# A decoder layer on one core: one column group taken earlier in the first pass, nine split matmuls, a second pass in another order

### What does this kernel compute?

```
z = x @ w_in + b_in                       # 1024 x 8192: pool, lru, b, c, h and three gate groups, 1024 columns each
y_pool = multiscale_pool(z_pool) ...      # trailing means, then a 256x256 product per group
y_lru  = rg_lru(z_lru) @ lru_w_out        # conv4, sigmoid gates r and i (ri), exp, tanh, sqrt, scan
y_conv = (z_b * conv3(z_c * z_h)) @ sconv_w_out
merged = gate0 * y_pool + gate1 * y_lru + gate2 * y_conv
x = LN(a * x + merged @ w_mix_out)        # then cross attention, then SwiGLU, each with its LayerNorm
```

### Which lines change?

In the first of the four passes group b is taken right behind lru: the order of the pass is `lru0 lru1 b0 b1 pool0 pool1 P1 P5 P6 P2 P7 pool_w ri P4 P3` (`A_ORDER_0`). Its result goes to banks 6 and 7, ACT copies it to `act32[:, 6:8]` in SBUF (`keep_b_of_first`) and `conv_out(0, l)` reads it there. The queues of ACT and DVE for the first pass are written out anew (`first_pass` in each). SP issues the loads of b0 and b1 ahead of those of h and c, behind waits for the low parts of lru0 and lru1. In the second pass ACT takes the high part of P6 and `keep_a` of P1 ahead of the second `conv_first`, and DVE the low part of P6 ahead of the second `conv_taps`. In nine P1 products (four in stage A, two in B, three in F) the first triple becomes `mm3_halves`: its middle matmul of 256 columns is issued as two of 128 columns with the same weights, one matmul and one weight load more.

```diff
     A_ORDER = "lru0 lru1 pool0 pool1 P1 P5 P6 P2 P7 pool_w ri b0 P4 b1 P3".split()
+    A_ORDER_0 = "lru0 lru1 b0 b1 pool0 pool1 P1 P5 P6 P2 P7 pool_w ri P4 P3".split()
     A_BODY, G_BODY = len(A_ORDER), 4
     A_ITERS = GROUPS
     B_SET, B_SETS, B_OUTS = 7, 6, 16
@@ -268,6 +269,7 @@
         p_hi = signal("p_hi", 2)
         x_first = signal("x_first")
...
 
+        def a_order(i):
+            return A_ORDER if i else A_ORDER_0
+
         def w_at(phase, s):
 
             n = FIRST[phase] + s
             if 2 <= n < B0:
...
             a_load(quarter(2), "pool", 0, 0, a_in[2])
             a_load(quarter(3), "pool", 0, 1, a_in[3])
+            sp.wait_ge(w_lo.sem, a_low(0, "lru0"))
+            a_load(quarter(0), "b", 0, 0, a_in[0])
+            sp.wait_ge(w_lo.sem, a_low(0, "lru1"))
+            a_load(quarter(1), "b", 0, 1, a_in[1])
             a_load(wx[:, W21], "h", 0, 0, a_in[4 + W21])
             a_load(wx[:, W22], "h", 0, 1, a_in[4 + W22])
             a_load(wx[:, W11], "c", 0, 0, a_in[4 + W11])
             a_load(wx[:, W12], "c", 0, 1, a_in[4 + W12])
             for i in range(A_ITERS):
                 final = i == A_ITERS - 1
-                sp.wait_ge(w_lo.sem, a_low(i, "lru0"))
-                a_load(quarter(0), "b", i, 0, a_in[0])
-                sp.wait_ge(w_lo.sem, a_low(i, "lru1"))
-                a_load(quarter(1), "b", i, 1, a_in[1])
+                if i:
...
@@ -846,6 +856,15 @@
                 nc.tensor.matmul(dst, st, mv_lo_part, start=False, stop=False, skip_group_check=shared)
                 return nc.tensor.matmul(dst, st_lo_part, mv_, start=False, stop=stop, skip_group_check=shared)
 
+            def mm3_halves(dst, st, st_lo_part, mv_, mv_lo_part, start):
+
+                nc.tensor.matmul(dst, st, mv_, start=start, stop=False, skip_group_check=True)
+                for half in range(2):
+                    part = slice(128 * half, 128 * half + 128)
+                    nc.tensor.matmul(dst[:, part], st, mv_lo_part[:, part], start=False, stop=False,
+                                     skip_group_check=True)
+                return nc.tensor.matmul(dst, st_lo_part, mv_, start=False, stop=False, skip_group_check=True)
+
...
@@ -944,6 +963,10 @@
                     half_tokens("A", 0, low, 0, {(0, 0): lambda: turn_x(TT - 1)})
                     pe.wait_ge(xt_lo.sem, xt_lo.done(2 * TT - 1))
                     half_tokens("A", 0, low, 1, {(1, 0): turn_par})
+                    pe.wait_ge(x_first.sem, x_first.done(2 * TT - 1))
+                    pe.wait_ge(par_done.sem, par_done.done(0))
+                    half_unit(0, "b0", mid)
+                    half_unit(0, "b1", mid)
                 else:
...
-                product("A", a_step(i, "P1"), A_CHAIN, x_part(0, 0), True)
+                product("A", a_step(i, "P1"), A_CHAIN, x_part(0, 0), True, halves=True)
...
-                    pe.wait_ge(par_done.sem, par_done.done(0))
+                    pe.wait_ge(b_kept.sem, b_kept.done(1))
...
                 pe.wait_ge(ypool.sem, ypool.done(j1))
-                half_unit(i, "b0", low)
+                if i:
+                    half_unit(i, "b0", low)
                 pe.wait_ge(a_chain.sem, a_chain.done(6 * i + 5))
                 if i == 0:
                     pe.wait_ge(bt_lo.sem, bt_lo.done(3))
                 product("A", a_step(i, "P4"), A_CHAIN, BT4, False)
-                half_unit(i, "b1", low)
+                if i:
+                    half_unit(i, "b1", low)
                 pe.wait_ge(ac_sum.sem, ac_sum.done(3 * i + 1))
                 product("A", a_step(i, "P3"), A_D, x_part(1, 1), False)
...
+            def product(phase, n, bank, x_part_, fresh, halves=False):
...
+                        if halves and l == 0 and k == 0:
+                            mm3_halves(ps[:, bank, 0:256], h_[:, k, 0:P], l_[:, k, 0:P], mh[:, k, :], ml[:, k, :], fresh)
+                            continue
...
-                product("B", b_step(s, "P1"), ba_bank(s), x_part(0, 0), True)
+                product("B", b_step(s, "P1"), ba_bank(s), x_part(0, 0), True, halves=s in (1, 3))
...
-                product("F", f_step(s, "P1"), a_bank(s), x_blocks[0, 0], True)
...
-            a_high(0, "pool0")
+            a_high(0, "b0")
+            a_high(0, "b1")
...
+            def keep_b_of_first():
+                act.wait_ge(weights_used.sem, a_used(0, "b1"))
+                for l in range(2):
+                    nc.scalar.activation(act32[:, 6 + l, :], ps[:, m_bank(0) + l, :], ACT.Copy).then_inc(b_kept.sem, 1)
+
+            def first_pass():
+                bt_high(0, BT1, TF11)
+                a_high(0, "pool0")
+                conv_first(0, 0)
+                conv_first(0, 1)
+                bt_high(1, BT2, TF22)
+                a_high(0, "pool1")
+                a_high(0, "P1")
+                v_high(0, 0)
+                keep_b_of_first()
+                a_high(0, "P5")
+                bt_high(2, BT3, TF12)
+                v_high(0, 1)
+                bt_high(3, BT4, TF21)
+                act.wait_ge(soft_step.sem, soft_step.done(1))
+                nc.scalar.activation(soft[:, 2, :], soft[:, 1, :], ACT.Exp).then_inc(soft_exp.sem, 1)
+                a_high(0, "P6")
+                for l in range(2):
+                    pool_in(0, l)
+                a_high(0, "P2")
+                keep_a(0, "P1", o[:, 0, :], B_C)
+                a_high(0, "P7")
+                p_high(0, 0)
+                p_high(0, 1)
+                a_high(0, "pool_w")
+                keep_a(0, "P6", o[:, 1, :], B_C)
+                a_high(0, "ri")
+                a_high(0, "P4")
+                act.wait_ge(ac_sum.sem, ac_sum.done(0))
+                keep_a(0, "P7", o[:, 0, :], B_H)
+                a_high(0, "P3")
+                pool_out(0)
+                a_high(1, "lru0")
+                gate_sigmoids(0)
+                a_high(1, "lru1")
+                gate_exps(0)
+                gate_roots(0)
+                a_high(1, "pool0")
...
+            for i in range(1, A_ITERS):
                 a_high(i, "pool1")
-                if i:
-                    out_first(i - 1)
-                else:
-                    bt_high(0, BT1, TF11)
+                out_first(i - 1)
                 a_high(i, "P1")
-                if i == 0:
-                    bt_high(1, BT2, TF22)
                 a_high(i, "P5")
                 conv_first(i, 0)
-                if i:
-                    conv_first(i, 1)
-                    v_high(i, 0)
+                if i == 1:
                     a_high(i, "P6")
-                    v_high(i, 1)
-                    for l in range(2):
-                        pool_in(i, l)
-                    a_high(i, "P2")
                     act.wait_ge(cnv_kept, 16 * i)
                     keep_a(i, "P1", o[:, 0, :], B_C)
-                else:
+                conv_first(i, 1)
+                v_high(i, 0)
+                if i > 1:
                     a_high(i, "P6")
-                    conv_first(i, 1)
-                    v_high(i, 0)
-                    a_high(i, "P2")
+                v_high(i, 1)
+                for l in range(2):
+                    pool_in(i, l)
+                a_high(i, "P2")
+                if i > 1:
+                    act.wait_ge(cnv_kept, 16 * i)
                     keep_a(i, "P1", o[:, 0, :], B_C)
...
+                if i == 0:
+                    dve.wait_ge(b_kept.sem, b_kept.done(l))
                 nc.vector.scalar_tensor_tensor(out=o[:, l, :] if i < A_ITERS - 1 else cnv_f[:, j, :],
-                                               in0=ps[:, l_bank(i) + l, :], scalar=par[:, B_B, j:j + 1],
+                                               in0=ps[:, l_bank(i) + l, :] if i else act32[:, 6 + l, :],
+                                               scalar=par[:, B_B, j:j + 1],
...
+            def first_pass():
+                bt_1()
+                a_low_part(0, "b0")
+                params()
+                a_low_part(0, "b1")
+                bt_3()
+                bt_2()
+                bt_low(0, BT1, TF11)
+                a_low_part(0, "pool0")
+                bt_4()
+                conv_taps(0, 0)
+                bt_low(1, BT2, TF22)
+                conv_taps(0, 1)
+                a_low_part(0, "pool1")
+                a_sum_1(0)
+                a_sum_3(0)
+                a_low_part(0, "P1")
+                a_sum_2(0)
+                rates()
+                v_low(0, 0)
+                bt_low(2, BT3, TF12)
+                v_low(0, 1)
+                a_low_part(0, "P5")
+                bt_low(3, BT4, TF21)
+                a_low_part(0, "P6")
+                pool_tile(0, 0)
+                a_low_part(0, "P2")
+                a_sum_4(0)
+                pool_tile(0, 1)
+                a_low_part(0, "P7")
+                pool_low(0, 0)
+                pool_low(0, 1)
+                a_low_part(0, "pool_w")
+                a_low_part(0, "ri")
+                c_first(0)
```

(101 more changed lines are left out.)

11 lines of the change are left out of this document (5 added, 6 removed).

### What does the profiler show before the change?

One profiled execution on the slowest core, in us unless ns is written; L12 is line 12 of the kernel. 1 busy time (PEld: TensorE's weight loads), 2 busy tenths in 40 slices (PEclk: granted clock), 3 DMA queues, 4 the chain that ended last, 5 costly groups with the idle time before them and its releaser, 6 DMA issues.

```text
span 1006.1 us, 15698 instructions
## 1 busy us (share of the span) xinstructions
PE 991.6 (99%) x6460; PEld 903.4 (90%) x6460; DVE 719.5 (72%) x909; ACT 503.5 (50%) x710; POOL 9.9 (1%) x22
## 2 busy tenths in 40 slices
PE   8999999999999999999999999999999999999997
PEld 8988889898999998888899998889999999988885
DVE  6979798796998885455675554589988888743336
ACT  6673846657575573123454443366554554623232
POOL 1000000000000000000000000000000000000000
PEclk9999999999999999999999999999999999999999
DMA  8243434315333344235163331223434332433212
GB/s 294 66 134 117 148 105 126 126 43 191 118 108 110 99 153 147 66 123 209 43 210 126 126 102 67 84 69 109 139 103 125 100 113 84 141 114 123 83 42 84
DMA packets 92165, 117.46 MB, mean 117 GB/s; under 512 B 3244, under 2 KB 82240, under 8 KB 92096
## 3 DMA queue, kind: packets, MB, share of 16 engines
q1 hardware_dynamic: 89328, 106.97, 32.6%
q0 software_dynamic: 2624, 9.47, 2.8%
q10 hardware_dynamic: 144, 0.05, 0.0%
HBM read 111.23 MB, written 5.24 MB: 116 GB/s over the span
## 4 chain that ended last, share of the span: by engine, by line
PE 87%; DVE 6%; ACT 4%; issue 2%; DMA 0%; DVEq 0%; POOL 0%; ACTq 0%; POOLq 0%
PE ps L845 28%; PE ps L846 28%; PE ps L847 28%; PE ps L874 1%; DVE wl L1981 1%; ACT wh L1410 1%; DVE o L2169 1%; ACT wh L1466 0%; DVE v L2031 0%; DVE wl L2182 0%; DMA raw<-in_w_in 0%; PE ps L1162 0%; PE ps L886 0%; ACT gates L1614 0%; ACT L1450 0%
## 5 line engine op out<-in xcount | busy, mean ns | idle before, releaser
L845 PE MATMUL ps<-xT_h,wh 128*128 128x256 f32 (+1 forms) x512 | 170.6, 333 | 0.4 <-DVE wl L1981 0.4
L846 PE MATMUL ps<-xT_l,wh 128*128 128x256 f32 (+1 forms) x512 | 169.8, 332 | 0.0
L847 PE MATMUL ps<-xT_h,wl 128*128 128x256 f32 (+1 forms) x512 | 169.7, 332 | 0.0
L1905 DVE TENSOR_TENSOR wl<-raw,wh 128x1024 fp32r<-128x1024 f32 x66 | 80.3, 1223 | 112.7 <-ACT wh L1354 112.7
L1354 ACT ACTIVATE wh<-raw 128x1024 fp32r<-128x1024 f32 x66 | 69.4, 1062 | 148.4 <-PE ps L847 136.2
L2182 DVE TENSOR_TENSOR wl<-raw,wh 128x1024 fp32r<-128x1024 f32 x72 | 87.5, 1223 | 54.3 <-ACT wh L1466 54.1
L1466 ACT ACTIVATE wh<-raw 128x1024 fp32r<-128x1024 f32 x72 | 75.5, 1058 | 96.7 <-PE ps L847 65.7
L845 PE MATMUL ps<-wh,st_h 128*128 128x512 f32 x304 | 118.8, 391 | 0.0
L847 PE MATMUL ps<-wh,st_l 128*128 128x512 f32 x304 | 118.3, 389 | 0.0
L846 PE MATMUL ps<-wl,st_h 128*128 128x512 f32 x304 | 118.3, 389 | 0.0
L845 PEld LDWEIGHTS ps<-xT_h,wh 128*128 128x128 f32 x512 | 96.2, 188 | 10.3 <-issue 0.8
(11 more groups left out here) (298 smaller groups left out, 2372.5 us busy)
## 6 DMA issues: line engine op xcount, KB each, us to landing
raw<-in_w_in SPq DMA_DIRECT2D x42, 512.0 KB, 3.8
raw<-in_ffn_w_down SPq DMA_DIRECT2D x11, 1024.0 KB, 4.9
raw<-in_ffn_w_gate SPq DMA_DIRECT2D x20, 512.0 KB, 4.1
wx<-in_w_in SPq DMA_DIRECT2D x16, 512.0 KB, 4.6
gb<-in_ffn_w_up SPq DMA_DIRECT2D x10, 512.0 KB, 3.9
raw<-in_ffn_w_up SPq DMA_DIRECT2D x10, 512.0 KB, 4.3
raw<-in_lru_w_out SPq DMA_DIRECT2D x8, 512.0 KB, 3.5
raw<-in_sconv_w_out SPq DMA_DIRECT2D x8, 512.0 KB, 3.4
```

The source lines that it names most:

```text
L845: nc.tensor.matmul(dst, st, mv_, start=start, stop=False, skip_group_check=shared)
L846: nc.tensor.matmul(dst, st, mv_lo_part, start=False, stop=False, skip_group_check=shared)
L847: return nc.tensor.matmul(dst, st_lo_part, mv_, start=False, stop=stop, skip_group_check=shared)
L1905: nc.vector.tensor_tensor(w_slot(wl, phase, s, size), src, w_slot(wh, phase, s, size).bitcast(F32), ALU.subtract).then_inc(w_lo.sem, 1)
```

### How fast was the old version?

| | us |
|---|---|
| median of three runs | 1006.19 |
| the three runs | 1005.30, 1006.19, 1012.96 |
| the profiled execution, time | 1007.92 |
| the profiled execution, span | 1006.1 |
| PE busy | 991.6 (99% of the span) |
| DVE busy | 719.5 (72%) |
| ACT busy | 503.5 (50%) |

### What did the forecast say?

PE was taken as the bound, by its matmul spacing and waits. Breaks of 13.2 instead of 4.1 us (+9.1) less 3.8 from spacing gave +5.3: profiled 1013.2, median 1.7 lower, 1011.5 us; range 1001 to 1019.

### What happened to the run time?

New time over old: 1.010, so slower.

| | before | after |
|---|---|---|
| median (runs) | 1005.8 us (1005.3 to 1013.0, 4) | 1018.3 us (1018.0 to 1018.7, 4) |
| ratio after / before | | 1.010, 95% interval 1.006 to 1.014 |
| profiled execution | 1007.9 us, span 1006.1 | 1018.5 us, span 1016.7 |
| A: start of stage B's first product | 249.31 | 261.94 |
| B: end | 374.56 | 384.23 |

The changed kernel is slower by 12.5 us in the medians and 10.6 in the spans. It is 12.6 late when stage A ends, wins 3.0 in stage B, loses 0.9 up to the end of F and nothing behind it. The forecast was 1011.5, with a range of 1001 to 1019.

A forecast was written before the change was run, and what follows sets the result against it.

The forecast's parts named there:

- the forecast's own case: Whole kernel: breaks as summed and split matmuls that work, 1007 to 1015 us, chance 0.37.
- P5, first pass: Stage A: PE waits for DVE, itself held by ACT's bt_high behind both conv_first; break 2.8 us, at least 1.4.
- The landing of b's first block: First-pass load: issued at 13.50, landing at 20.5, holding DVE up some 2 us; 1.4 us bound on P5's break.
- P7: Stage A, first pass: PE waits because ACT's keep_a of P6 comes late; break 2.4 us, bound 1.5.
- lru1: Stage A, second pass: low lru1 stands behind the recurrence on DVE; break 4.2 us, bounds 3.5 and 4.5.
- P2: Stage A, second pass: DVE sets the pace; break 2.8 to 4.4 us, taken 3.6, replacing P6's 2.16.
- P7, second pass: Stage A, second pass: a small break of 0.2 us beside the one at P2.
- the clock: Rival: PE's clock falls in a break, 1.7 us, mostly absorbed behind lru1, whole behind P2; 1013.2 us, chance 0.12.
- The spacing: 256-column matmuls leave split pairs at the fast spacing: gain 3.8 us net, after 0.9 for nine pairs.
- Stage A: Spacing: five products in passes three and four gain 1.1 us; 0.3 may be lost in the first two.
- Stage B: Spacing: behind P1 of its second set 35 products turn fast, gaining 3.85 us.
- Stage F: Fast already, so no gain; up to 7.3 us lost if slow. Pairs without effect or F slow: chance 0.25.

The follow-up runs named there:

- e7: The changed kernel with ACT's bt_high of the second sum ahead of conv_first of the second channel tile in the first pass: 1016.7 us.
- e6: The changed kernel with DVE's low part of lru1 for the second pass right behind lru_iv instead of behind lru_input: 1013.1 us.
- e11: The changed kernel with keep_a of P1 in the second pass behind the high part of v of the second tile, not ahead of conv_first: 1013.05 us.
- e5: The changed kernel with unread transposes keeping PE busy in its four waits, ahead of P5, P7, lru1 and P2: 1014.3 us.
- e8: The changed kernel without the three split matmuls of stage F: seven runs 1015.9 to 1018.2 us, three 1024.4 to 1025.0.
- e12: The changed kernel with the edits of e11, e6 and e7 together: 1009.5 us, ratio to the kernel before 1.0015.
- e2_no_pairs: The changed kernel with all nine split matmuls taken out, the reordering kept: median 1025.2 us, profiled run 1018.4.
- e13: The kernel before with a single split matmul, in the second set's P1 of stage B: 1005.4 us.
- e1: The kernel before with the nine split matmuls alone, no queue moved: 1004.85 us, ratio 0.995.
- e3: The kernel before with the nine split matmuls and the change's order of the second pass, the first pass old: 1008.6 us.

### Why was the prediction right, and where it was not?

- *Range and direction.* The time is in the range, at its far end, and the sign was right. It is outside the 1007 to 1015 of the forecast's own case, and the median is above the 1016 from which I had called it slower (0.23); the ratio of 1.010 lies on that line.
- *P5, first pass:* forecast 2.8, measured 2.68, with the reason that e7 confirms. The landing of b's first block was over-sized: SP issued it at 11.29 instead of 13.50, DVE started sooner, and P5's break stayed because the wait for bt_high (2.63) took up the lead.
- *P7:* 2.4 forecast, 2.26 measured, behind keep_a of P6 as said.
- *lru1:* 4.2 forecast, 3.85 measured, with low lru1 as releaser; e6 shows that it was the recurrence.
- *P2:* 3.6 forecast, 4.28 measured, under its bound of 4.4. I had named the wait of keep_a for P1 as "up to 1.6 more", and half counted it. It is the whole break: with it taken out (e11) nothing of it is left. The 27.6 us that DVE "needed" from low lru1 on had waits in them that are not work. *P7, second pass:* 0.2 forecast, none measured.
- *The step that failed: the clock.* It was a rival of 0.12, priced at 1.7 once, with the sentence that behind lru1 it would be "mostly absorbed, because P2 then waits for DVE and not for PE". The price was right for each of these falls, but there were three. It was right by a weak row: the profile gives a granted clock of 1.00 for the stretch of transposes from which I took it, so no row shows that they ran at the lower level. The P7, lru1 and P2 of this kernel show the price, at 0.50. And the absorption was wrong on this kernel: P2 waits for DVE, DVE for ACT, and ACT for PE's P1, so PE's lateness comes back to PE. e5 gave 4.0 us back. Where the chain behind a break does not lead through PE, absorption does work: in the profile of e8 the clock fell behind P5 instead, and the wait ahead of P7 shrank from 2.10 to 0.80. I had taken breaks longer than any in the trace as the risk; one of 2.26 was enough, and in e7 and e12 the clock fell there with almost no break ahead of P5.
- *The spacing.* "Pairs leave it fast" held for all nine. A pair cost about the 0.1 reckoned:

```profile
45.74 0.28 PE L861 MATMUL ps<-xT_h,wh 128*128 128x256 f32 x1
45.86 0.33 PE L864 MATMUL ps<-xT_l,wh 128*128 128x128 f32 x2
46.03 0.34 PE L866 MATMUL ps<-xT_h,wl 128*128 128x256 f32 x1
46.20 0.28 PE L855 MATMUL ps<-xT_h,wh 128*128 128x256 f32 x1
```

The two halves span 0.17 where one whole takes 0.12, and the matmul behind them takes 0.17 as well: the triple takes 0.46 instead of 0.35, 0.11 more. So the transposes, 0.11 apart, were a fair row for it. The Trainium skill (TensorE: Matmul & The Clock Gate, Back-to-back issue gap) also has a figure for matmuls of 128 columns with their weight loads in a sustained stream, about 81 ns, which the forecast left out. The transposes of rows 5 differ from it (110), and the measurement decides.

Stage A won 1.2 (0.4 reckoned, net). Its sum had five products at the fast spacing in passes three and four; there were four, since P1 with its pair takes 2.86.

Stage B won 3.0 (3.65 reckoned), and in this run not by its pair. The fast spacing begins ahead of it, behind a wait of 0.43 for DVE at 273.84:

```profile
274.97 0.28 PE L855 MATMUL ps<-tb,wh 128*128 128x256 f32 x1
...
276.67 0.28 PE L861 MATMUL ps<-xT_h,wh 128*128 128x256 f32 x1
```

These are 15 steps of 0.113, and at 276.67 stands the first matmul of the pair's triple. `e2_no_pairs` did the same without any pair. So the size of this term came about partly by luck; that a pair would have turned the spacing is shown by other traces, as in e13 above. PE, now faster, meets DVE's low part at 290.94 (0.38 shown) and is at the slow spacing again for a part of one product.

Stage F was not "fast already": behind the new stage A it was entered slow, and its pair at 699.39 turned it. Of the 0.9 lost up to its end, where 0.3 were reckoned for three pairs, 0.5 lie ahead of F (the 256-column matmuls from 685.4 on were slow) and 0.4 in F.
- *The sum.* In spans +10.6 instead of +5.3: clock +5.1, spacing +0.5, the rest cancels but for 0.3. The forecast of 1011.5 was missed by another 1.5, since it took the profiled run to be 1.7 above the median, and that of after is 0.2 above.

### What carries over to other kernels?

Add to the length of each new break of PE what the lower clock can cost behind it (here 1.7 us, for 2.3 us of wait as for 4.3, and up to 2.9 in other kernels of this case), and call it absorbed only where no wait downstream leads back to PE. Before an operation is moved forward in an in-order queue, look at what it waits for: keep_a, moved up to serve P6, held up conv_first, taps and low P2, and cost 5.3 us; three operations later it held up nothing. A step done early may also be cover taken away from a later, serial piece of work; that is argued here and not shown.

### What did the runs show of the hardware?

- The clock does not follow the length of a break alone. It fell behind all six breaks of 3.8 us ahead of lru1 and all six of 4.1 to 4.3 ahead of P2 that the profiles hold. In the first pass of the changed kernel, where breaks of 2.2 to 3.0 stand ahead of P7 (0.8 in e8) and mostly of P5 too, and PE isn't filled, it fell once in seven of eight profiles, in one of these behind P5. In e11, with 2.30 shown ahead of P7, it did not fall; nor with 3.23 ahead of P6 in e12, nor with about 2.1 ahead of P6 in the kernel before, e1 and e13.
- A fall costs 1.6 to 2.9 us. It costs most where the clock falls while PE still waits: in e3 and e6 ahead of P2 (2.5 and 2.4 us) and in e11, where PE began lru1 at 85.20, the clock was at 0.50 from 84.3 on, and lru1 took 8.30 instead of 5.44:

```profile
84.50:91.00 6.50, 5.80 (x14) 4.56 (x15) 6.46 (x8) 1.13 (x2) 0.00 (x0) 0.50 0.45 132
```

The Trainium skill (TensorE: Matmul & The Clock Gate, Why this matters for your kernels) warns of idle gaps between bursts of matmuls. The traces agree, and show a fall behind a gap of 2.10 shown (2.26 as counted here) ahead of P7.
- 256-column matmuls with a weight load each have two spacings, 0.1133 and 0.1177, at the same granted clock. Which one a stretch gets differs from run to run of one kernel, and a short wait of PE can change it in either direction (to fast behind the 0.43 at 273.84, to slow behind a gap of 0.34 between two starts at 289.68 in e6, up to the next split matmul at 312.4). One matmul split into two of 128 columns turned slow to fast in every place looked at, for 0.11 us; why it does is open.
